# Compressed pages of a decoder step: 16 chunks of 32 pages in two homes, products of 256 columns

## The chip, the core and the metric

The kernel runs on one core of one Trainium2 chip. The metric is device time in microseconds (us) of a whole launch. A core has five engines with an instruction queue each: TensorE (PE; its weight loads are shown as PEld), VectorE (DVE), ScalarE (ACT), GpSimd (POOL) and SyncE (SP). SP computes nothing; it waits and issues transfers (DMA).

## The reference, cut to what matters

One layer of a decoder is computed for 512 prompt positions and for 8 decode requests of 4 positions each. The part at stake is the compressed branch of the decode requests. Every request has 32 pages of 128 old rows of keys and as many of values, found by a page table. Rows are taken in overlapping blocks of 32 with stride 16; each block goes through a small MLP:

```
segs   = x.reshape(b, nseg, 16, g, dh)
blocks = concatenate([segs[:, 0:nc], segs[:, 1:nc+1]], axis=2) + pe
flat   = moveaxis(blocks, 3, 2).reshape(b, nc, g, 32 * dh)
kcmp   = gelu(flat @ w1 + b1) @ w2        # the same for the values, with weights of their own
```

So the first matmul has two halves, one for the even and one for the odd segment of a block. The kernel gets both from three products in place of four: one with the odd segments, one with the even ones, and one of the difference of the segments with the difference of the weights.

## The kernel before, in words

The program is a row of blocks (`with nc.Block()`), each with one instruction list for each engine. Where a block ends, all engines meet before the next block starts. Three blocks matter here.

The **first block** (L509) projects the input: 15 tiles of weights (`t_tile`), each with two halves of 16 PE records, and counts them in `w_used`. SP feeds the weights through a ring of six slots (`wr`), and once slots are free it loads the first pages into them.

The **second block** (L1301) works on the prompt's attention in 16 steps (`PAIRS`; a step is one query head of each group and one tile of 128 queries, with 4 key tiles in the first four steps, then 3, 2 and 1). Between the small matmuls of a step PE is given pieces of the page products as filler. The order is written out by hand in `Parts`: all engines take the same pieces in the same order, 12 before the first step, then 6 in each of the first 14 steps. Where a piece is taken, its engine waits for what the piece needs.

The page products before: a chunk is 16 pages of a request's keys or of its values, 2048 columns of 128 partitions. There are 32 chunks, four a request, and a piece is one of a chunk's three products: 8 matmuls with 128 columns (`parts_pe`, L1032; in fp32 each leaves two records in the trace, so a piece is 16 records). The three products of a chunk lie in one PSUM bank, 6 or 7 in turn. ACT copies the first product to the hidden rows (L1061), DVE adds the other two (L1071, L1073) and then makes the segments' difference for the chunk after next (`diff`, L1011; POOL makes the first two). When a chunk's third product ends, `s_x` counts up.

The pages have four homes of 2048 columns: two for even half-requests (slots 2 and 3 of the ring, and the rows `row`), and two for odd ones (slots 0, 1, 4 and 5). SP loads them page by page, with the page number read from the table into a register, eight numbers at a time (L350). `load_even` (L498) has one transfer of 64 KB for each page and each of keys and values; `load_odd` (L505) has one transfer of 128 KB for both. A request is thus 16 + 32 = 48 transfers, all 8 requests 384, of which 32 are issued in the first block. SP issues in order and waits ahead of each group for the home's chunk to be multiplied.

The **third block** (L1891) projects the dilated branch. Its first six weight units are loaded by SP at the end of the second block.

Of the kernel before, what the change touches and what calls it, by code (L numbers as in the profile page):

```python
# [21 lines left out]
P = 128  # L22
# [3 lines left out]
B = 8  # L26
# [242 lines left out]
def trunk(nc, t):  # L269

    ctx = ExitStack()
    with ctx:
# [3 lines left out]
        def sem(name):  # L276
            return ctx.enter_context(nc.semaphore(name))
# [3 lines left out]
        row = sb("row", [P, R_END])  # L281
# [20 lines left out]
        def ring_slot(wr, u):  # L302
            return wr[:, u % RING, :]
# [65 lines left out]
        wr = sb("wring", [P, RING, UNIT], pR)  # L369
# [108 lines left out]
        s_xl = [sem("even_keys_landed"), sem("even_values_landed"), sem("odd_pages_landed")]  # L478
        s_x = sem("chunk_summed")
# [5 lines left out]
        def chunk_home(c):  # L485
            return cx_even[c % 2] if c // 2 % 2 == 0 else cx_odd[:, c % 2, :]

        def chunk_landed(eng, c):
            eng.wait_ge(s_xl[c % 2 if c // 2 % 2 == 0 else 2], 256 * (c // 4 + 1))
# [4 lines left out]
        def load_even(sp, q, v):  # L494
            for i in range(16):
                if i % 8 == 0:
                    pages = page_numbers(mybir.EngineType.SP, q // 2 * PAGES + 16 * (q % 2) + i, 8)
                sp.dma_start(cx_even[v][:, P * i:P * i + P], page_of(pages[i % 8], v)  # L498
                             ).then_inc(s_xl[v], 16)

        def load_odd(sp, q):
            for i in range(16):
                if i % 8 == 0:
                    pages = page_numbers(mybir.EngineType.SP, q // 2 * PAGES + 16 * (q % 2) + i, 8)
                sp.dma_start(cx_odd[:, :, P * i:P * i + P],  # L505
                             t["cmp_pages"][bass.ds(pages[i % 8], 1), :, :, :].rearrange(
                                 "o v p n -> p (o v) n")).then_inc(s_xl[2], 16)

        with nc.Block() as block:  # L509
            @block.sync  # L510
            def _(sp):
# [29 lines left out]
                sp.wait_ge(sm["w_used"], 16)  # L541
                load_even(sp, 0, 0)
# [5 lines left out]
                load_even(sp, 0, 1)  # L548
# [211 lines left out]
            def _(pe):  # L760
# [53 lines left out]
                for n in range(4):  # L814
# [52 lines left out]
        cxp = sb("cxp", [P, 2, JJ, 2 * SEGP + 2], p2)  # L867
# [8 lines left out]
        cx_diff = (sb("cx_diff", [P, UNIT], p2)[:, :],  # L876
                   cxp[:, :, :, :].rearrange("p v j n -> p (v j n)")[:, 0:UNIT])
# [109 lines left out]
        class Parts:  # L987


            def __init__(self):  # L990
                self.n, self.left = 0, 3 * CHUNKS_FIRST

            def step(self):
                self.left = min(6, 3 * CHUNKS - self.n)

# [6 lines left out]
        def diff(eng, c):  # L1002

            chunk_landed(eng, c)
            if c >= 2:
                eng.wait_ge(s_x, c - 1)
            elif c == 1:

                eng.wait_ge(s_hid, 2)
            x = chunk_home(c).rearrange("p (a e n) -> p a e n", a=16, e=2)  # L1010
            eng.tensor_tensor(cx_diff[c % 2].rearrange("p (a n) -> p a n", a=16),  # L1011
                              x[:, :, 0, :], x[:, :, 1, :], ALU.subtract).then_inc(s_xd if c >= 2 else s_xd2, 1)

        def parts_pe(pe, parts):
            for n in parts:
                c, part = n // 3, n % 3
                kv = c % 2
                if part == 0:
                    chunk_landed(pe, c)
                    if c >= 2:  # L1020
# [5 lines left out]
                x = chunk_home(c).rearrange("p (a e g j m) -> p a e g j m", a=16, e=2, g=G, j=JJ)  # L1026
                d = cx_diff[c % 2].rearrange("p (a g j m) -> p a g j m", a=16, g=G, j=JJ)
                for jj in range(JJ):
                    w, rows = ((w1[:, kv, jj, :], x[:, :, 1, :, jj, :]),
                               (w1[:, kv, JJ + jj, :], x[:, :, 0, :, jj, :]),  # L1030
                               (w_diff[kv][:, P * jj:P * jj + P], d[:, :, :, jj, :]))[part]
                    last = pe.matmul(  # L1032
                        banks[6 + c % 2][:, P * part:P * part + P].rearrange(
                            "p (g a m) -> p g a m", g=G, m=4),
                        w, rows.rearrange("p a g m -> p g a m"), start=(jj == 0), stop=(jj == JJ - 1))
                if part == 2:
                    last.then_inc(s_x, 1)

        def chunk_blocks(c, shift):

            b, h, kv = c // 4, c // 2 % 2, c % 2
            at = 1 + P * h - shift
            return hid[:, b % 2, kv, :, at:at + P].rearrange("p g (m e) -> p g m e", e=2)

        def chunk_product(c, part):
            return banks[6 + c % 2][:, P * part:P * part + P].rearrange("p (g m) -> p g m", g=G)

        def both(x):
            return x.unsqueeze(3).to_broadcast([P, G, 64, 2])

        def parts_act(act, parts):
            for n in parts:
                c = n // 3
                if n % 3 < 2:
                    continue
                b = c // 4
                act.wait_ge(s_x, c + 1)
                if c % 4 == 0 and b >= 2:

                    act.wait_ge(s_tp, group2_at(2 * b - 3, "project") + 1)  # L1060
                act.activation(chunk_blocks(c, 0), both(chunk_product(c, 0)), ACT.Identity,  # L1061
                               bias=bias[:, c % 2:c % 2 + 1]).then_inc(s_xe, 1)

        def parts_dve(dve, ch, parts):
            for n in parts:
                c = n // 3
                if n % 3 < 2:
                    continue
                dve.wait_ge(s_xe, c + 1)
                even = chunk_blocks(c, 0)[:, :, :, 0]  # L1070
                ch.link(dve.tensor_tensor(even, even, chunk_product(c, 2), ALU.add))  # L1071
                x = chunk_blocks(c, 1)
                dve.tensor_tensor(x, x, both(chunk_product(c, 1)), ALU.add).then_inc(s_xa, 1)  # L1073
                if c + 2 < CHUNKS:
                    diff(dve, c + 2)
# [225 lines left out]
        with nc.Block() as block:  # L1301
            @block.sync
            def _(sp):
                for q in range(1, CHUNKS // 2):
                    if q % 2:
                        if q >= 3:
                            sp.wait_ge(s_x, 2 * q - 2)
                        load_odd(sp, q)
                    else:
                        for v in range(2):  # L1310
                            sp.wait_ge(s_x, 2 * q - 3 + v)
                            load_even(sp, q, v)
                sp.wait_ge(s_x, CHUNKS)
                load_units(sp, wr, U_DIL, RING)

            @block.gpsimd
            def _(pool):
                for c in range(2):
                    diff(pool, c)
# [785 lines left out]
        ring = sb("ring", [P, NQ, GB, 512], p4)  # L2105
# [62 lines left out]

        def quad_landed(eng, n):
# [21 lines left out]
        def load_quad(eng, engine, who, n):  # L2191
# [6 lines left out]
            slot = ring[:, n % NQ, :, :]  # L2198
# [89 lines left out]
        def window_pe(pe, gg):  # L2288
# [20 lines left out]
            for j in range(GB):  # L2309
                last = pe.matmul(banks[7][NS * j:NS * j + NS, :], qb[:, GB * gg + j, :],  # L2310
                                 ring[:, n % NQ, j, :], start=True, stop=True)
# [9 lines left out]
        def sel_pe(pe, gg, c):  # L2321
# [4 lines left out]
            for j in range(GB):  # L2326
                last = pe.matmul(banks[4 + c % 2][NS * j:NS * j + NS, :], qb[:, GB * gg + j, :],
                                 ring[:, n % NQ, j, :], start=True, stop=True)
# [7 lines left out]
        def dil_step_pe(pe, gg, c):  # L2336
            n = QAT["dil_k", gg, c]
            quad_landed(pe, n)
            for k in (range(4) if c == 0 else ((c - 1) // 2,)):
                g = 0 if c == 0 else 1 + (c - 1) % 2  # L2340
                at = P * k if c == 0 else 0
                for j in range(GB):
                    last = pe.matmul(banks[(2, 0, 1)[g]][NS * j:NS * j + NS, 0:GLEN[g]],
                                     lq[gg][:, j, g, 32 * k:32 * k + 32],
                                     ring[:, n % NQ, j, at:at + GLEN[g]], start=(k == 0),
# [100 lines left out]
        def values_pe(pe, gg, k):  # L2446
# [12 lines left out]
            for i, (c0, m) in enumerate(turns_of(k)):  # L2459
                for j in range(GB):  # L2460
                    b = GB * gg + j
                    if k < 9:
                        v = ring[:, n % NQ, j, P * i:P * i + P]
# [49 lines left out]
        def dil_values_pe(pe, gg, c):  # L2513
# [10 lines left out]
            for j in range(GB):  # L2524
                v = ring[:, n % NQ, j, :] if c < 9 else dvn[:, j, :]
# [242 lines left out]
        wr7 = sb("wring7", [P, 6, UNIT], p6)  # L2768
# [712 lines left out]
```

## Time and profile before

| | us |
|---|---|
| median of 3 runs | 1702.91 |
| lowest and highest | 1696.1 and 1708.7 |
| the profiled execution, its own time | 1713.18 |
| its span in the trace | 1711.5 |
| PE busy (share of the span) | 1591.7 (93%) |
| DVE busy | 807.6 (47%) |
| ACT busy | 306.7 (18%) |
| POOL busy | 191.8 (11%) |

The span is what the trace covers; the execution's own time is some 2 us more. The profiled execution lies 10 us above the median. In the timeline a row is a run of like instructions: start, length from the first start to the last end, engine (SPq is SP's queue of transfers), line, what is written from what, and how many. The clock is the granted TensorE clock as a share of full speed.

### The profile page before, as it was taken

Reading aid. Unit: us, or ns where it says so; the run is one execution under the profiler, and the core shown is the slowest. Engines: PE = TensorE matmul, PEld = TensorE weight load, DVE = VectorE, ACT = ScalarE, POOL = GpSimd, SP = SyncE. Lnnn points to the kernel's source line nnn. Section 1 sums busy time; section 2 is a strip of 40 time slices with the busy share of each in tenths; the row PEclk is TensorE's granted clock in tenths of the full one; section 3 lists DMA queues with packets and bytes.
Section 4 is the critical chain, followed back from the end, with each engine's and each line's share of the span. In section 5 each row is a group of like instructions: output and inputs, shape, how many; then the busy total and the mean of one; then the engine's idle time right before and its main releaser. Section 6 shows DMA issues by size and latency. Waiting matters only on the chain. (4 is left out here: it accounts for less than half of the span.)

```text
span 1711.5 us, 25862 instructions
## 1 busy us (share of the span) xinstructions
PE 1591.7 (93%) x9452; PEld 1257.3 (73%) x9452; DVE 807.6 (47%) x1757; ACT 306.7 (18%) x830; POOL 191.8 (11%) x333
## 2 busy tenths in 40 slices
PE   8999999999799999998588887889989999999997
PEld 3787888899688887776345555568878888888885
DVE  3532666676545456566513210024667666632334
ACT  2220144434402122324011321100010000000000
POOL 0001300000000000100265564400000000000000
PEclk9999999999899999999699999899999999999999
DMA  9997443444399988823599997955221222222221
GB/s 304 355 339 258 123 129 103 120 121 126 110 344 325 376 309 327 294 77 109 191 326 318 327 315 264 335 207 190 75 74 60 88 75 85 88 74 84 89 74 52
DMA packets 188975, 326.90 MB, mean 191 GB/s; under 512 B 21105, under 2 KB 123058, under 8 KB 187954
## 3 DMA queue, kind: packets, MB, share of 16 engines
q1 hardware_dynamic: 157138, 182.76, 32.5%
q0 software_dynamic: 27104, 129.65, 21.4%
q10 hardware_dynamic: 4608, 12.85, 2.2%
q8 instruction: 75, 1.23, 0.3%
q14 instruction: 50, 0.41, 0.1%
HBM read 307.71 MB, written 109.32 MB: 244 GB/s over the span
## 5 line engine op out<-in xcount | busy, mean ns | idle before, releaser
L1610 PE MATMUL bank<-hT,wring 128*128 128x272 f32 x704 | 181.6, 400 | 1.9 <-PEq L1301 1.2
L2205 POOL DMA_DIRECT2D ring<-in_sel_pages x256 | 139.5, 545 | 227.8 <-issue 163.0
L1610 PEld LDWEIGHTS bank<-hT,wring 128*128 128x128 f32 x704 | 131.0, 192 | 31.6 <-issue 4.6
L2590 PEld LDWEIGHTS bank<-hT,xk 128*128 128x128 f32 x512 | 102.1, 205 | 53.9 <-issue 32.2
L2590 PE MATMUL bank<-hT,xk 128*128 128x272 f32 x512 | 136.7, 423 | 0.0
L2843 PE MATMUL bank<-hT,wring 128*128 128x272 f32 x392 | 95.4, 392 | 0.0
L1032 PEld LDWEIGHTS bank<-wring,w 128*128 128x128 f32 x768 | 89.5, 194 | 8.0 <-issue 7.5
L1032 PE MATMUL bank<-wring,w 128*128 128x128 f32 x768 | 94.3, 279 | 0.0
L2843 PE MATMUL bank<-aT,wring 128*128 128x272 f32 x352 | 85.9, 392 | 0.0
L2843 PEld LDWEIGHTS bank<-hT,wring 128*128 128x128 f32 x392 | 74.5, 190 | 15.4
L324 POOL DMA_DIRECT2D out_new_dil<-in_cache_dil x24 | 15.1, 634 | 559.0 <-DMA out_new_dil<-in_cache_dil 267.9
L2843 PEld LDWEIGHTS bank<-aT,wring 128*128 128x128 f32 x352 | 66.9, 190 | 13.8
L2839 DVE TENSOR_TENSOR wsum<-wring 128x512 f32<-128x512 f32 x35 | 24.0, 687 | 102.8 <-PE bank L2843 100.6
L2843 PE MATMUL bank<-th,wsum 128*128 128x272 f32 x240 | 59.9, 392 | 0.0
L461 PE MATMUL bank<-hT,wring 128*128 128x272 f32 (+1 forms) x240 | 57.5, 393 | 0.3 <-PE bank L452 0.3
L464 PE MATMUL bank<-hT,wring 128*128 128x272 f32 (+1 forms) x240 | 57.4, 392 | 0.0
L461 PEld LDWEIGHTS bank<-hT,wring 128*128 128x128 f32 (+1 forms) x240 | 44.0, 184 | 11.9 <-issue 1.5
L2843 PEld LDWEIGHTS bank<-th,wsum 128*128 128x128 f32 x240 | 45.6, 190 | 9.4
L464 PEld LDWEIGHTS bank<-hT,wring 128*128 128x128 f32 (+1 forms) x240 | 44.2, 184 | 10.8
L1610 PE MATMUL bank<-ht,att 128*128 128x272 f32 x176 | 47.2, 405 | 4.6 <-ACT att L1639 4.6
L2843 PE MATMUL bank<-hT,wsum 128*128 128x272 f32 x184 | 45.9, 392 | 0.0
L1610 PE MATMUL bank<-ht,wring 128*128 128x272 f32 x176 | 45.0, 393 | 0.0
(414 smaller groups left out, 2700.2 us busy)
## 6 DMA issues: line engine op xcount, KB each, us to landing
wring<-in_w SPq DMA_DIRECT2D x147, 512.0 KB, 4.5
out_new_dil<-in_cache_dil POOLq DMA_DIRECT2D x8, 8176.0 KB, 46.4
wring<-in_cmp_pages SPq DMA_DIRECT2D x128, 128.0 KB, 2.3
ring<-in_sel_pages POOLq DMA_DIRECT2D x256, 64.0 KB, 4.4
ring<-in_sel_pages SPq DMA_DIRECT2D x256, 64.0 KB, 4.3
out_new_dil<-in_cache_dil POOLq DMA_DIRECT2D x8, 2032.0 KB, 15.1
ring<-in_dil_k SPq DMA_DIRECT2D x9, 1024.0 KB, 8.0
ring<-in_dil_k POOLq DMA_DIRECT2D x9, 1024.0 KB, 6.6
```

Of the source, the lines that this page charges most:

```text
L324: eng.dma_start(dst[b, 0:w - S, :].rearrange("w c -> (w c)").rearrange("(m a n) -> a m n", a=16, m=m), src[b, S:w, :].rearrange("w c -> (w ...
L461: pe.matmul(banks[n % 2][0:m, 0:HT], w[:, k * P:k * P + m], hT[:, k, 0:HT], start=(k == 0), stop=(k == KD - 1))
L464: last = pe.matmul(banks[2 + n % 2][0:m, 0:HT], w[:, k * P:k * P + m], hT[:, k, HT:NT], start=(k == 0), stop=(k == KD - 1))
L1032: last = pe.matmul(banks[6 + c % 2][:, P * part:P * part + P].rearrange("p (g a m) -> p g a m", g=G, m=4), w, rows.rearrange("p a g m -> p ...
L1610: mm = pe.matmul(product_bank(p, n), w[:, P * k:P * k + P], HH[x][:, k, :], start=(k == 0), stop=(k == 3))
L2205: eng.dma_start(slot[:, j, P * i:P * i + P], t["sel_pages"][bass.ds(page, 1), :, P * kv:P * kv + P].rearrange("o p n -> (o p) n")).then_in ...
L2590: mm = pe.matmul(gate_bank(h), gw[u % 2][:, P * k:P * k + P], hT[:, k, HT * hf:HT * hf + HT], start=(k == 0), stop=(k == KD - 1))
L2839: return dve.tensor_tensor(w[out], w[x], w[y], op)
L2843: mm = pe.matmul(bank, w[:, P * k:P * k + P], b[:, k, :], start=first and k == 0, stop=last and k == k_tiles - 1)
```

## The change

A chunk becomes all 32 pages of a request's keys or of its values: 16 chunks of 4096 columns. A product has 8 matmuls of 256 columns and a bank of its own (6 and 7 in turn by product). A piece is half a product, 4 matmuls (8 records), so that there are again 6 pieces a step, and a chunk a step in place of two. The four homes become two: ring slots 0 to 3 for values, slots 4 and 5 with `row` behind them for keys; for this the ring and `row` are one allocation that lives through the whole kernel, unit u goes to slot (u + 3) mod 6, and later parts of the kernel use the same memory for three of their four gather slots and for their last weight ring. All pages come one by one with 64 KB for keys or values: 64 transfers a request, 512 in all, 64 of them in the first block. The difference of the segments has one home for a chunk, made in two halves.

```diff
-        CHUNKS = 4 * B
-        CHUNKS_FIRST = 4
+        CHUNKS = 2 * B
+        CHUNKS_FIRST = 2
-        cx_even = (wr[:, 2:4, :].rearrange("p u n -> p (u n)"), row[:, 0:2 * UNIT])
-        cx_odd = wr[:, :, :].rearrange("p (h u) n -> p h (u n)", h=3)[:, 0::2, :]
+        cx = (wrx[:, 4 * UNIT:8 * UNIT], wrx[:, 0:4 * UNIT])
...
-        def load_even(sp, q, v):
-            for i in range(16):
...
-        def load_odd(sp, q):
-            for i in range(16):
...
+        def load_chunk(sp, c):
+            for i in range(PAGES):
                 if i % 8 == 0:
-                    pages = page_numbers(mybir.EngineType.SP, q // 2 * PAGES + 16 * (q % 2) + i, 8)
-                sp.dma_start(cx_odd[:, :, P * i:P * i + P],
-                             t["cmp_pages"][bass.ds(pages[i % 8], 1), :, :, :].rearrange(
-                                 "o v p n -> p (o v) n")).then_inc(s_xl[2], 16)
+                    pages = page_numbers(mybir.EngineType.SP, c // 2 * PAGES + i, 8)
+                sp.dma_start(cx[c % 2][:, P * i:P * i + P], page_of(pages[i % 8], c % 2)
+                             ).then_inc(s_xl[c % 2], 16)
...
                 sp.wait_ge(s_ws, 1)
-                sp.wait_ge(sm["w_used"], 16)
-                load_even(sp, 0, 0)
+                sp.wait_ge(sm["w_used"], 15)
+                load_chunk(sp, 0)
                 sp.wait_ge(s_t_read, 14)
                 sp.wait_ge(s_t_readS, 10)
                 sp.dma_start(t["kvT"], kvT[:, :, :]).then_inc(sm["out_done"], 16)
                 sp.dma_start(t["kvS"], kvS[:, :, :]).then_inc(sm["out_done"], 16)
 
-                load_even(sp, 0, 1)
+                sp.wait_ge(sm["w_used"], 19)
+                load_chunk(sp, 1)
...
+        def diff(eng, c, half):
+
+            if half == 0:
+                chunk_landed(eng, c)
+                if c:
+                    eng.wait_ge(s_x, 3 * c)
+            elif c == 0:
 
                 eng.wait_ge(s_hid, 2)
...
+        def part_bank(c, part):
+
+            return banks[6 + (3 * c + part) % 2][:, 0:256]
...
             for n in parts:
-                c, part = n // 3, n % 3
+                c, part, half = n // 6, n // 2 % 3, n % 2
                 kv = c % 2
-                if part == 0:
+                if half == 0 and part == 0:
                     chunk_landed(pe, c)
-                    if c >= 2:
-                        pe.wait_ge(s_xa, c - 1)
-                if part == 2:
+                    if c:
+                        pe.wait_ge(s_xa, 2 * c - 1)
+                if half == 0 and part == 1 and c:
+                    pe.wait_ge(s_xa, 2 * c)
+                if half == 0 and part == 2:
                     if c == 0:
                         pe.wait_ge(s_wd, 2)
-                    hold(pe, *((s_xd, c - 1) if c >= 2 else (s_xd2, c + 1)))
+                    pe.wait_ge(s_xe, c + 1)
+                    hold(pe, *((s_xd, 2 * c) if c else (s_xd2, 2)))
...
-                for jj in range(JJ):
+                for jj in range(4 * half, 4 * half + 4):
...
-                if part == 2:
+                if half:
                     last.then_inc(s_x, 1)
...
+                c = n // 6
+                if n % 6 == 0 and c:
+                    diff(dve, c, 1)
+                elif n % 6 == 3:
+                    dve.wait_ge(s_xe, c + 1)
+                    dve.wait_ge(s_x, 3 * c + 2)
+                    x = chunk_blocks(c, 1)
+                    dve.tensor_tensor(x, x, both(chunk_product(c, 1)), ALU.add).then_inc(s_xa, 1)
+                elif n % 6 == 5:
+                    dve.wait_ge(s_xa, 2 * c + 1)
+                    dve.wait_ge(s_x, 3 * c + 3)
+                    even = chunk_blocks(c, 0)[:, :, :, 0]
+                    dve.tensor_tensor(even, even, chunk_product(c, 2), ALU.add).then_inc(s_xa, 1)
+                    if c + 1 < CHUNKS:
+                        diff(dve, c + 1, 0)
...
-                for q in range(1, CHUNKS // 2):
-                    if q % 2:
-                        if q >= 3:
-                            sp.wait_ge(s_x, 2 * q - 2)
-                        load_odd(sp, q)
-                    else:
-                        for v in range(2):
-                            sp.wait_ge(s_x, 2 * q - 3 + v)
-                            load_even(sp, q, v)
-                sp.wait_ge(s_x, CHUNKS)
-                load_units(sp, wr, U_DIL, RING)
+                for c in range(2, CHUNKS):
+                    sp.wait_ge(s_x, 3 * (c - 2) + 3)
+                    load_chunk(sp, c)
+                sp.wait_ge(s_x, 3 * CHUNKS - 3)
+                load_units(sp, wr, U_DIL, 2)
+                sp.wait_ge(s_x, 3 * CHUNKS)
+                load_units(sp, wr, U_DIL + 2, RING - 2)
```

## Rows read from the trace of the kernel before

**Rows 1.** The page's busy times: engine, us (share of the span), instructions.

```profile
PE 1591.7 (93%) x9452; PEld 1257.3 (73%) x9452; DVE 807.6 (47%) x1757; ACT 306.7 (18%) x830; POOL 191.8 (11%) x333
```

**Rows 2.** Windows of the second block: busy of each engine, clock, DMA share, GB/s.

```profile
173.50:208.30 34.80, 34.80 (x276) 31.82 (x276) 20.29 (x45) 6.73 (x23) 13.31 (x19) 0.92 0.44 122
208.30:451.50 243.20, 234.57 (x2139) 212.17 (x2138) 160.96 (x427) 103.17 (x331) 0.00 (x0) 1.00 0.40 114
451.50:468.30 16.80, 9.33 (x61) 6.11 (x60) 8.03 (x32) 8.05 (x30) 0.00 (x0) 0.63 0.52 188
```

**Rows 3.** Waits of PE, 173 to 468 us: total us, times, longest.

```profile
PE bank L1152 <- DVE att L1235: 7.5, 7, 1.8
...
PE bank L1143 <- PEq L509: 3.1, 1, 3.1
```

**Rows 4.** Timeline of SP's queue, 142 to 432 us: start, length, transfers.

```profile
142.38 10.80 SPq L498 DMA_DIRECT2D wring<-in_cmp_pages  x16
...
159.42 10.98 SPq L498 DMA_DIRECT2D row<-in_cmp_pages  x16
...
172.55 0.44 SPq L556 DMA_DIRECT2D scr_v<-newn  x1
...
188.21 9.79 SPq L498 DMA_DIRECT2D wring<-in_cmp_pages  x16
198.75 8.77 SPq L498 DMA_DIRECT2D row<-in_cmp_pages  x16
209.12 9.69 SPq L505 DMA_DIRECT2D wring<-in_cmp_pages  x16
...
230.04 8.77 SPq L498 DMA_DIRECT2D row<-in_cmp_pages  x16
...
258.89 8.65 SPq L498 DMA_DIRECT2D wring<-in_cmp_pages  x16
268.29 9.29 SPq L498 DMA_DIRECT2D row<-in_cmp_pages  x16
...
296.57 10.17 SPq L498 DMA_DIRECT2D wring<-in_cmp_pages  x16
307.49 10.25 SPq L498 DMA_DIRECT2D row<-in_cmp_pages  x16
...
421.85 10.57 SPq L505 DMA_DIRECT2D wring<-in_cmp_pages  x16
```

**Rows 5.** DMA issues, 150 to 470 us: count, KB each, median us to landing.

```profile
wring<-in_cmp_pages SPq DMA_DIRECT2D x128, 128.0 KB, 2.3
...
wring<-in_cmp_pages SPq DMA_DIRECT2D x119, 64.0 KB, 1.9
```

**Rows 6.** Timeline of PE: last tile, block start, pieces, last chunk, 272-column products.

```profile
159.65 3.83 PE L464 MATMUL bank<-hT,wring 128*24 128x272 f32 x16
...
173.50 3.78 PE L1143 MATMUL bank<-kvT,qaT 64*128 64x512 f32 x8 [3.05 <-PEq L509]
...
335.66 1.95 PE L1032 MATMUL bank<-cxp,con 128*128 128x128 f32 x16
337.54 1.53 PE L1210 MATMUL bank<-obT,v_nat 128*64 128x128 f32 x24
...
435.52 3.84 PE L1032 MATMUL bank<-wring,w 128*128 128x128 f32 x32
...
449.61 1.95 PE L1032 MATMUL bank<-cxp,con 128*128 128x128 f32 x16
...
474.40 2.00 PE L1610 MATMUL bank<-ht,att 128*128 128x272 f32 x8
476.23 2.00 PE L1610 MATMUL bank<-hT,wring 128*128 128x272 f32 x8
```

**Rows 7.** Timeline of POOL and ACT at the first chunks' difference and copy.

```profile
191.11 2.35 POOL L1011 TENSOR_TENSOR cxp<-row 128x1024 f32<-128x1024 f32 x1 [15.28 <-PE bank L894]
...
193.88 0.46 ACT L1061 ACTIVATE hid<-bank,bias 128x256 f32<-128x256 f32 x1
```

More of the change, by code:

```diff
@@ L280, in trunk @@
         con = sb("con", [P, C_END])
-        row = sb("row", [P, R_END])
+        wrx = sb("wring", [P, RING * UNIT + R_END])
+        wr = wrx[:, 0:RING * UNIT].rearrange("p (u n) -> p u n", u=RING)
+        row = wrx[:, RING * UNIT:]
         norm_g = sb("norm_g", [P, 3, KD])
@@ L368, in trunk @@
         p12 = ExitStack()
-        wr = sb("wring", [P, RING, UNIT], pR)
         att = sb("att", [P, 5904], pR)
@@ L990, in __init__ @@
             def __init__(self):
-                self.n, self.left = 0, 3 * CHUNKS_FIRST
+                self.n, self.left = 0, 6 * CHUNKS_FIRST
             def step(self):
-                self.left = min(6, 3 * CHUNKS - self.n)
+                self.left = min(6, 6 * CHUNKS - self.n)
             def take(self, n=None):
@@ L1000, in take @@
                 return range(self.n - n, self.n)
-        def diff(eng, c):
-            chunk_landed(eng, c)
-            if c >= 2:
-                eng.wait_ge(s_x, c - 1)
-            elif c == 1:
-                eng.wait_ge(s_hid, 2)
-            x = chunk_home(c).rearrange("p (a e n) -> p a e n", a=16, e=2)
-            eng.tensor_tensor(cx_diff[c % 2].rearrange("p (a n) -> p a n", a=16),
-                              x[:, :, 0, :], x[:, :, 1, :], ALU.subtract).then_inc(s_xd if c >= 2 else s_xd2, 1)
+        def diff(eng, c, half):
[4 more added lines that the diff above has]
+            elif c == 0:
+                eng.wait_ge(s_hid, 2)
+            x = chunk_home(c)[:, 2 * UNIT * half:2 * UNIT * half + 2 * UNIT].rearrange(
+                "p (a e n) -> p a e n", a=16, e=2)
+            eng.tensor_tensor(cx_diff[:, UNIT * half:UNIT * half + UNIT].rearrange("p (a n) -> p a n", a=16),
+                              x[:, :, 0, :], x[:, :, 1, :], ALU.subtract).then_inc(s_xd if c else s_xd2, 1)
@@ L1065, in parts_dve @@
             for n in parts:
[L1066 to L1075, printed above, removed]
+                c = n // 6
+                if n % 6 == 0 and c:
[12 more added lines that the diff above has]
+                        diff(dve, c + 1, 0)
         def square_act(act, n, kv):
@@ L1303, in _ @@
             def _(sp):
-                for q in range(1, CHUNKS // 2):
-                    if q % 2:
-                        if q >= 3:
-                            sp.wait_ge(s_x, 2 * q - 2)
-                        load_odd(sp, q)
-                    else:
-                        for v in range(2):
-                            sp.wait_ge(s_x, 2 * q - 3 + v)
-                            load_even(sp, q, v)
-                sp.wait_ge(s_x, CHUNKS)
-                load_units(sp, wr, U_DIL, RING)
+                for c in range(2, CHUNKS):
[5 more added lines that the diff above has]
+                load_units(sp, wr, U_DIL + 2, RING - 2)
             @block.gpsimd
             def _(pool):
-                for c in range(2):
-                    diff(pool, c)
+                for half in range(2):
+                    diff(pool, 0, half)
                 pool.wait_ge(s_scr, 48)
@@ L2524, in dil_values_pe @@
             for j in range(GB):
-                v = ring[:, n % NQ, j, :] if c < 9 else dvn[:, j, :]
+                v = quad(n)[:, j, :] if c < 9 else dvn[:, j, :]
                 last = pe.matmul(banks[3][NS * j:NS * j + NS, :],
```

65 lines of the change are left out of this document (31 added, 34 removed).

## The prediction

> **What bounds the kernel now.** I read the page's busy times first: PE is busy for 93% of the span and no other engine for half of it [rows 1]. That is a mean over stages, so I cut out the second block, which the change rewrites. In its 14 steps with page products (208.3 to 451.5 us, 17.4 us a step) PE is busy for 234.6 of 243.2 us at full clock, DVE for 161, and the DMA engines are 40% loaded [rows 2]. PE's waits there are short and on DVE [rows 3]. So PE is the bound, and a cheaper product would show in the time, if nothing else is near.
>
> The busy times leave out SP, which only issues, so the timeline of its queue comes next [rows 4]. Between 188.21 and 230.04 us four groups of 16 loads follow each other with no wait that the products could cause: 41.83 us for 64 loads, **0.654 us a load**, the reads of page numbers included. Groups of 64 KB loads (10.54 and, from 258.89 to 268.29, 9.40 us) and the group of 128 KB loads between take the same time, so it is the issue that costs and not the bytes; a load lands 1.9 to 2.3 us after its issue [rows 5]. From 188.21 to 432.42 us SP issues 336 loads, which at that pace is 220 of 244 us: **SP is occupied for 90%**. PE leads by a little only.
>
> **The products.** A piece of 16 records of 128 columns takes 1.88 us to the next work (335.66 to 337.54), 0.1175 us a record; eight records of 272 columns, with weights of the same size, take 1.83 (474.40 to 476.23), 0.229 a record [rows 6]. By width, 256 columns take 0.215. Before there are 32 × 48 = 1536 records, 180.5 us; after 768, 165.4: a gain of 15 us at best. At worst none, if what is lost at 128 columns (0.1175 against 0.108 by width) grows with the columns or comes back at each piece, of which there are 96 before and after. I take 15, the nearest rows, but it lies on the path only while PE is the bound.
>
> A rule speaks to this. The rows say that a record's cost goes with its columns. The Trainium skill (TensorE: Matmul & The Clock Gate, Back-to-back issue gap) gives 81 ns a matmul at 128 columns and 131 at 512 in a stream with weight loads; by that, as an estimate, 256 columns cost 0.6 of two 128s and the products would gain some 72 us. The rows at 272 columns disagree.
>
> **The first block's end.** All engines start the second block together at 173.5, PE after 3.1 us of waiting at the block's end [rows 3, 6]; SP's last issue ends at 173.0 [rows 4]. After, chunk 0 (32 loads) can start one tile earlier, some 7.3 us (two halves like the row at 159.65), and is issued by about 157. But chunk 1 waits for the last tile, which ends at 159.65 + 3.83 = 163.5. Then 1.0 us to the first load (between groups the queue shows 0.75 and 1.6), 32 loads at this stretch's 10.8 to 11.0 us for 16, so 22.6, and the stores that took 2.6 us behind the loads before (170.4 to 173.0): SP ends at 189.7, the second block starts at 190.2, **16.7 us later**. Nothing lies beside it: the tiles are done, and all engines stand at the meeting. At the pace of 0.654 it is 1.7 less.
>
> **The second block.** Time is counted from its start. Chunk 0's third product needs POOL's second half of the difference (it now waits for the prompt's hidden sums, as chunk 1's did, and ended at 20.0) and, newly, ACT's copy of the first product (ended at 20.8 [rows 7]; twice the columns, so 21.1). With two pieces of 1.8 us behind, chunk 0 is done at 24.8 and its home is free. From there SP issues 14 chunks of 32 loads: 448 × 0.654 = 292.8 us, 20.9 a chunk, where PE needs 17.4. Lead and landing add 1.0 + 1.9 − 0.5 = 2.4. From the first piece of the last chunk to the end of the block it is 468.3 − 435.5 = 32.8 us as before [rows 2, 6].
>
> What is queued behind the waits: PE stands at the first piece of a step until all 32 pages have landed, with that step's attention behind it. DVE stands at the first half of the next difference, at the end of a chunk's pieces, and behind it is the normalising of the next pair, for which PE's transposes wait. So after a landing PE has one or two pieces and then waits for DVE: the difference's half (below 0 nothing, above the 2.35 us that POOL takes for as many columns [rows 7]) comes first; 1.5 us, once at the end, on the path. In the other steps it lies beside SP's issuing, as do the separate banks' waits on `s_xa`. The sum is 24.8 + 292.8 + 2.4 + 32.8 + 1.5 = 354.3 us, against 294.8 before: **59.5 us longer**, and the gain on the products is hidden. The smaller number of ACT and DVE instructions is worth nothing: DVE has a third of its time free, ACT more than half.
>
> Does SP wait as well? It does if a chunk is not multiplied when SP has issued the next one. A chunk lands, takes 16.0 us from first to last piece (435.52 to 451.56, in a step of the shortest kind for attention), and SP is through with the next 18 to 19 us after the landing. PE starts each step after some 4 us of standing: in the last stretch, after longer waits, the granted clock was 0.63, and at the block's start eight score records took 3.78 us [rows 2, 6]. That is the lower of the two levels, 1.2 GHz, for a while; 2 us more a step still fits.
>
> The sections behind, with their moved memory, keep order and waits; the first weights of the third block have the 16.8 us after the last chunk, as before [rows 2], and the output copies on POOL's queue only shift. I cost these at nothing.
>
> **Sum:** 16.7 + 59.5 = 76 us. The profiled execution (1713.2 us, span 1711.5) would come to 1789; it stands 10 us above the median, so from 1702.9 I get **1779 us**. The unknown is the pace: the slowest pair of groups (296.57 to 307.49, 10.92) adds 13 us, the fastest (9.40) takes off 30.
>
> **Rivals.**
>
> 1. *The loads stay hidden* (not slower). The place is SP's queue in the second block, and it decides at 17.4 us for 32 loads, 0.543 a load. Inside the best group it is (8.77 − 0.44) / 15 = 0.555 [rows 4]; so the gaps between groups would have to vanish. For it: those gaps are not the issue itself. Then the later start and the products are left, 16.7 − 15.1: 1705 us, or 1720 without a gain on the products. Beside it stands the Trainium skill (DMA: Bandwidth & Descriptors, Issuing engines are not separate DMA queues): a sequencer's time to start a DMA is usually small relative to the DMA; by that rule the number of loads would hardly count. Here 0.654 us is a third of a landing, and one queue has to issue 32. Chance 0.07.
> 2. *Weights bound the products* (faster). If a record's spacing is that of its weight load, 768 records take 90 us, not 180.5; with rival 1 as well 1703 + 16.7 − 90 = 1629. The 272-column rows speak against it, and with SP as the bound it would not show. 0.03.
> 3. *The two homes make a chain.* If the wait for the probabilities and the lower clock stretch a chunk to 24 us, SP waits for homes: two chunks take 20.9 + 24 plus 2.9 for lead and landing, 23.9 each, 14 × 3.0 = 42 us more: 1821. It decides from 18 us; DVE's 66% load says that it is reached now and then at most. 0.10.
>
> That the change does not do what it says I leave out: widths, homes and loads stand in the diff.
>
> **Range and chances.** The forecast has 0.80, with 1745 to 1800 from the bounds of the pace, the shorter first stretch and a chain now and then. It leaves out the three rivals, 0.20. About 1% is what a measurement of this kernel tells from no change (its runs lie 0.7% apart): faster 0.03 (rival 2), same 0.07 (rival 1), slower 0.90.
>
> **What would show it.** SP's queue after 190 us as an unbroken row of 64 KB loads, 20 to 21 us a chunk; PE and DVE waiting for `wring<-in_cmp_pages` in every step; the second block starting near 190 and lasting some 354 us; 256-column records 0.215 apart; a lower granted clock in the steps. Wrong would be: a pace below 0.55 us a load, a block that starts before 180, or SP waiting for products for most of a step.

## The result, and the profile after

The changed kernel takes 1767.7 us (median of 4 runs, 1759.6 to 1774.6) against 1701.9 before: ratio **1.039 [1.034, 1.044]**, 66 us slower. I had forecast 1779, in a range of 1745 to 1800. The profiled execution after has a span of 1758.0 us, that of before 1711.5; the medians are some 19 us further apart than these two, and where that lies is told below.

The page's busy times after (us, share of the span, instructions), to be read against [rows 1]:

```profile
PE 1591.7 (91%) x8684; PEld 1228.1 (70%) x8684; DVE 803.7 (46%) x1725; ACT 302.6 (17%) x814; POOL 192.4 (11%) x333
```

PE does as much as before in 768 fewer records. What was lost is standing time. The second block, cut as in [rows 2] (the stretch ahead of the block, up to the first released load, the steps, the end; busy of PE, PEld, DVE, ACT, POOL, then granted clock, DMA share, GB/s):

```profile
173.00:187.62 14.62, 0.00 (x0) 0.03 (x1) 0.00 (x0) 0.00 (x0) 0.01 (x1) 0.50 0.37 103
...
187.62:211.50 23.88, 22.04 (x122) 17.68 (x124) 11.57 (x26) 2.11 (x7) 9.56 (x12) 0.91 0.02 3
211.50:507.00 295.50, 252.96 (x1517) 199.00 (x1518) 164.50 (x406) 103.53 (x332) 3.78 (x8) 0.94 0.36 104
507.00:525.40 18.40, 11.12 (x69) 7.40 (x68) 9.30 (x40) 7.85 (x32) 0.00 (x0) 0.66 0.32 115
```

In the first row nothing computes: the engines stand at the meeting while transfers run. In the third row PE is busy for 86% where it was 96%. Its waits after, over the second block (total us, times, longest), to be read against [rows 3]:

```profile
PE bank L1034 <- DMA wring<-in_cmp_pages: 33.5, 11, 7.8
PE bank L1148 <- PEq L501: 17.6, 1, 17.6
PE bank L1170 <- DVE att L1300: 6.9, 3, 4.8
...
PE bank L1034 <- ACT hid L1061: 1.8, 1, 1.8
```

The same view for DVE has the difference of the segments waiting for the same transfers:

```profile
DVE cxd L1006 <- DMA wring<-in_cmp_pages: 47.0, 12, 6.8
```

SP's queue after, against [rows 4] (start, length, transfers):

```profile
134.63 26.70 SPq L498 DMA_DIRECT2D wring<-in_cmp_pages  x32
161.43 0.38 SPq L537 DMA_DIRECT2D out_kvT<-kvT  x1
161.86 2.24 SPq L538 DMA_DIRECT2D out_kvS<-kvS  x1
166.01 18.67 SPq L498 DMA_DIRECT2D wring<-in_cmp_pages  x32
...
186.74 0.44 SPq L549 DMA_DIRECT2D scr_v<-newn  x1
212.42 278.86 SPq L498 DMA_DIRECT2D wring<-in_cmp_pages  x448
491.38 19.23 SPq L339 DMA_DIRECT2D wring<-in_w  x6
```

The row at 212.42 is the picture of the case: 448 loads with no break, 278.86 / 448 = **0.622 us a load**, 19.9 a chunk, where PE's step took 17.4. Most of it is one steady rhythm of SP: the starts of two loads lie 0.525 us apart in the median, and 1.07 after every eighth load, where SP reads the next eight page numbers. That makes 0.59; the other 0.03 are single loads whose issuing took longer. SP waits for nothing inside the row.

PE after, against [rows 6]: the block's start, the longest landing wait, a piece 0.06 us cheaper than before, and the last chunk.

```profile
187.62 3.79 PE L1148 MATMUL bank<-kvT,qaT 64*128 64x512 f32 x8 [17.58 <-PEq L501]
...
233.29 3.50 PE L1034 MATMUL bank<-wring,w 128*128 128x256 f32 x8 [7.75 <-DMA wring<-in_cmp_pages]
236.63 0.60 PE L1170 MATMUL bank<-con,att 128*128 128x128 f32 x4
...
345.52 1.89 PE L1034 MATMUL bank<-cxd,con 128*128 128x256 f32 x8
347.34 0.65 PE L1121 MATMUL bank<-hid,w 128*64 128x255 f32 x4
...
492.91 5.12 PE L1034 MATMUL bank<-wring,w 128*128 128x256 f32 x16 [6.72 <-DMA wring<-in_cmp_pages]
...
525.42 2.15 PE L1611 MATMUL bank<-hT,wring 128*128 128x272 f32 x4 [1.21 <-PEq L1306]
```

The piece at 345.52 gives way after 1.82 us (347.34 − 345.52), where 128 columns took 1.88. Right after the wait of 7.75 us eight records take 3.34 us, not 1.8, since the clock has fallen. The windows of those records and of the stretch behind them have a granted clock of 0.54, near the lower level of 1.2 GHz, and then 1.00:

```profile
233.29:236.63 3.34, 3.34 (x9) 2.66 (x9) 3.34 (x5) 0.00 (x0) 0.00 (x0) 0.54 0.41 116
237.06:246.00 8.94, 8.94 (x52) 7.61 (x51) 5.09 (x9) 3.08 (x5) 0.00 (x0) 1.00 0.38 108
```

So in the two profiles the second block starts 14.1 us later (187.62 against 173.5) and is 42.9 longer (337.8 against 294.9): 57.0. Of the rest, the third block is equal (363.4 and 363.8) and so is everything behind the fourth (582.8 and 583.4). The **fourth block**, in which PE reads the gathered pages, is 286.4 against 295.9. Over all 14 profiles of this study it varies from 281.2 to 302.9 us, while the third keeps to 362.6 to 363.9 and the rest to 582.1 to 584.8. That is where executions of one kernel differ, so what changes there must be read from medians and rates, not from two profiles. One number differs at once, the landing of the gathered pages (KB each, median us from issue to landing). First before, then after:

```profile
ring<-in_sel_pages POOLq DMA_DIRECT2D x256, 64.0 KB, 4.4
ring<-in_sel_pages SPq DMA_DIRECT2D x256, 64.0 KB, 4.3
```

```profile
wring<-in_sel_pages POOLq DMA_DIRECT2D x256, 64.0 KB, 5.1
wring<-in_sel_pages SPq DMA_DIRECT2D x256, 64.0 KB, 5.0
```

### The profile page after: what moved, and what is told of

The parts are those of the page before. It is cut to its first block and busy times, and to the rows that moved or that the text cites. A ratio compares the mean times of both kernels' runs of the same rounds, so it can differ in the third digit from the quotient of the medians.

```text
span 1758.0 us, 24695 instructions
## 1 busy us (share of the span) xinstructions
PE 1591.7 (91%) x8684; PEld 1228.1 (70%) x8684; DVE 803.7 (46%) x1725; ACT 302.6 (17%) x814; POOL 192.4 (11%) x333
## 5 line engine op out<-in xcount | busy, mean ns | idle before, releaser
L1034 PE MATMUL bank<-wring,w 128*128 128x256 f32 x512 | 133.6, 413 | 33.5 <-DMA wring<-in_cmp_pages 33.5
L2213 POOL DMA_DIRECT2D wring<-in_sel_pages x256 | 140.0, 547 | 216.0 <-issue 153.1
L1034 PEld LDWEIGHTS bank<-wring,w 128*128 128x128 f32 x512 | 102.3, 208 | 56.3 <-DMA wring<-in_cmp_pages 39.1
L1006 DVE TENSOR_TENSOR cxd<-wring 128x1024 f32<-128x1024 f32 x30 | 36.6, 1220 | 47.0 <-DMA wring<-in_cmp_pages 47.0
```

Of the source, the lines that this page charges most:

```text
L1006: eng.tensor_tensor(cx_diff[:, UNIT * half:UNIT * half + UNIT].rearrange("p (a n) -> p a n", a=16), x[:, :, 0, :], x[:, :, 1, :], ALU.subt ...
L1034: last = pe.matmul(part_bank(c, part).rearrange("p (g a m) -> p g a m", g=G, m=4), w, rows.rearrange("p a g m -> p g a m"), start=(jj == 0 ...
L2213: eng.dma_start(slot[:, j, P * i:P * i + P], t["sel_pages"][bass.ds(page, 1), :, P * kv:P * kv + P].rearrange("o p n -> (o p) n")).then_in ...
```

## The experiments

Theory: SP's issue of twice as many small loads sets the pace of the second block, and chunk 1's loads hold up its start. Rivals: the two homes make a chain, in which a load waits for its home and the products wait for the load; the wide products or their banks cost something themselves; or the moved memory does.

**Two queues.** POOL issues pages 16 to 31 of every chunk from the third on; the bytes and their number stay.

```diff
-                    load_chunk(sp, c)
+                    load_chunk(sp, c, z=PAGES // 2)
...
+                for c in range(2, CHUNKS):
+                    pool.wait_ge(s_x, 3 * (c - 2) + 3)
+                    if c > 2:
+                        pool.wait_ge(s_xp, 16 * PAGES // 2 * (c - 2))
+                    load_chunk(pool, c, mybir.EngineType.Pool, PAGES // 2)
```

> The changed kernel, but from chunk 2 on pages 16 to 31 are issued by POOL and pages 0 to 15 by SP; bytes, homes, products and the first block as they are. Theory (SP's issue of one load after another bounds the second block, 0.62 us a load, 19.9 us a chunk): 10 us of issue a chunk on each queue, so PE bounds the steps again; the second block falls from 337.6 us to 290 to 305, the kernel from 1768 to between 1720 and 1735. The block's start stays near 187.6. Rival (the two homes make a chain: a chunk is multiplied before its home is loaded, with DVE's difference behind the landing): the steps stay near 19 to 20 us, the kernel within 10 us of 1768. Rival (the bytes in small packets take the time, not the issue): also no change.

1729.5 us, ratio 1.014 [1.010, 1.018]: 42 us of the 66 come back. SP's queue needs 234.65 us for its half and now waits for homes (at 0.622 us a load the issuing alone would be 139); PE's only wait for these pages left is one of 6.4 us:

```profile
211.17 234.65 SPq L502 DMA_DIRECT2D wring<-in_cmp_pages  x224
```

```profile
PE bank L1038 <- DMA wring<-in_cmp_pages: 6.4, 1, 6.4
```

The block starts at 186.1 and takes 294.2 us, the length of before. With the same two homes and the same bytes the loss in the block is gone, so it was the issuing by one engine; the chain of homes is out.

**Chunk 1 later.** Chunk 1 is loaded at the start of the second block instead of at the end of the first.

```diff
-                sp.wait_ge(sm["w_used"], 19)
-                load_chunk(sp, 1)
...
+                load_chunk(sp, 1)
                 for c in range(2, CHUNKS):
```

> The changed kernel, but SP issues chunk 1 at the start of the second block instead of at the end of the first. Nothing else moves, and chunk 1 is wanted only some 24 us into the second block. Theory (SP's 32 loads behind the last tile hold back the meeting of all engines, with nothing beside them): the second block starts near 173.5 in place of 187.6, its length stays near 338 us, and the kernel is 14 us faster, near 1754. Rival (the later start is made good in the block, whose loads are what counts, so the 14 us only move): no change, within 4 us of 1768.

1758.3 us, 1.031 [1.027, 1.036]. The block starts at 173.34 and is as long as in after (338.2):

```profile
174.19 302.34 SPq L498 DMA_DIRECT2D wring<-in_cmp_pages  x480
```

The 32 loads no longer hold up the meeting; the queue has them behind 174.19 without a break, as SP had to stand there anyway until chunk 0 was multiplied. In the profiles that is 14.3 us. The medians differ by 9.4 and the ratios by 13, give or take 11, so the later start is shown by the trace, and its price better by the kernel with both edits, below.

**Before with more loads.** Before, with each transfer of 128 KB cut in two of 64: products, homes and memory as before, 512 loads.

```diff
-                sp.dma_start(cx_odd[:, :, P * i:P * i + P],
-                             t["cmp_pages"][bass.ds(pages[i % 8], 1), :, :, :].rearrange(
-                                 "o v p n -> p (o v) n")).then_inc(s_xl[2], 16)
+                for v in range(2):
+                    sp.dma_start(cx_odd[:, v, P * i:P * i + P], page_of(pages[i % 8], v)
+                                 ).then_inc(s_xl[2], 16)
```

> The kernel before with one edit: each load of an odd half-request is issued as two of 64 KB, so that a request is 64 loads as in the changed kernel, 480 of them in the second block in place of 352. Chunks, four homes, 128-column products and the first block stay. Theory (the number of loads on SP's queue is the cost): 480 loads by 0.62 to 0.65 us are 299 to 314 us where the block had 258 from its first load to its last; the kernel is 40 to 57 us slower than before, 1742 to 1759. Rival (the two large homes or the wide products are the cost): at most 10 us slower.

1743.7 us, 1.021 [1.017, 1.025], with the second block 332.9 us long, 38 more than before. The number of loads alone, without any other part of the change, gives nearly the whole lengthening, and the wait has the same face:

```profile
DVE cx_diff L1012 <- DMA wring<-in_cmp_pages: 61.7, 8, 12.1
```

**Both.** Two queues, and chunk 1 in the second block (POOL issues its second half between the two halves of the first difference).

```diff
-                for half in range(2):
-                    diff(pool, 0, half)
+                diff(pool, 0, 0)
+                load_chunk(pool, 1, mybir.EngineType.Pool, PAGES // 2)
+                diff(pool, 0, 1)
```

> Both edits at once: chunk 1 in the second block, and from chunk 1 on half of each chunk's pages issued by POOL. Theory: the gains add, 14 us from the block's start and 33 to 47 us from the steps, so 1706 to 1721; if PE then gains all of the 15 us on the products, below 1700 and faster than before. Rival (chain of the two homes): near 1754, as with chunk 1 later alone.

1711.7 us, 1.0047 [1.0023, 1.0070]: a further 16 us back. The block starts at 173.73 and takes 292.5 us, 2.4 less than before. Yet the kernel is still slower than before, with nothing left in the first two blocks to say why.

**Narrow products.** The kernel with both, with products of 128 columns again (a piece is one group's product).

```diff
-                for jj in range(4 * half, 4 * half + 4):
+                for jj in range(JJ):
...
-                        part_bank(c, part).rearrange("p (g a m) -> p g a m", g=G, m=4),
-                        w, rows.rearrange("p a g m -> p g a m"), start=(jj == 0), stop=(jj == JJ - 1))
+                        part_bank(c, part)[:, P * half:P * half + P].rearrange("p (a m) -> p a m", m=4),
+                        w, rows[:, :, half, :], start=(jj == 0), stop=(jj == JJ - 1))
```

> e4 (two queues, chunk 1 later) with the width undone: a piece is one group's 8 matmuls of 128 columns in place of 4 of 256; loads, homes and banks stay. Theory now: in the trace of the changed kernel a piece takes 1.82 us to the next work where it took 1.88 before (1.73 against 1.78 ahead of a transpose), so the width is worth 0.06 us a piece, 5 to 6 us over 96; this kernel is 3 to 7 us slower than e4, near 1717. Rival (the 15 us of the prediction, 0.1175 a record against 0.215): 12 to 16 us slower, near 1726.

1719.4 us, 1.0099 [1.0079, 1.0120]: 0.52% or 9 us more than with 256 columns, give or take 5. The timeline of PE has a piece ahead of the same score product with 256 and with 128 columns, in this order:

```profile
347.00 1.89 PE L1036 MATMUL bank<-wring,w 128*128 128x256 f32 x8
348.82 0.41 PE L1159 MATMUL bank<-kcP,qaT 64*128 64x31 f32 x4
```

```profile
330.12 1.95 PE L1036 MATMUL bank<-wring,w 128*128 128x128 f32 x16
332.00 0.41 PE L1159 MATMUL bank<-kcP,qaT 64*128 64x31 f32 x4
```

1.82 against 1.88 us; 96 pieces × 0.06 = 5.8 us. The block is 2.7 us longer in these two profiles. The three readings, 9, 5.8 and 2.7, put the width at some 6 us where nothing else bounds the block; my 15 is above all of them.

**Before with the layout alone.** The shared allocation, the gather slots and the last weight ring as in after, all else as before.

```diff
-        row = sb("row", [P, R_END])
+        wrx = sb("wring", [P, RING * UNIT + R_END])
+        wr = wrx[:, 0:RING * UNIT].rearrange("p (u n) -> p u n", u=RING)
+        row = wrx[:, RING * UNIT:]
...
-        ring = sb("ring", [P, NQ, GB, 512], p4)
+        rest = sb("ring", [P, NQ - 3, GB, 512], p4)
```

> The kernel before with the memory alone changed: ring and row in one allocation that lives throughout, three of the four gather slots of the block behind the dilated projection in it, and the last weight ring too. Chunks, loads, products and order are those of before. Theory of layout (the gathered pages land later in the moved slots: a median of 4.7 to 5.1 us in all four kernels that have them, 4.0 to 4.4 in the two that do not, and that block is bound by transfers): 6 to 12 us slower than before, 1708 to 1714, all of it in that block. Rival (that block only scatters from run to run, 286 to 303 us in six profiles): within 3 us of before.

1714.0 us, 1.0077 [1.0053, 1.0101]: 13 us for memory that I had costed at nothing. The second block is as before (293.9). The gathered pages land in 5.1 and 5.0 us, as in after. The slots begin at byte 121600 of each partition before, and three of the four at 26272 after; the one is a multiple of 256, the other not even of 64.

**Shifted.** The kernel with both, its ring 96 bytes further on: 26368, a multiple of 256 (a gap behind makes 512 bytes in all, so that what follows keeps its place to 512).

```diff
+        sb("gap0", [P, 24])
         wrx = sb("wring", [P, RING * UNIT + R_END])
+        sb("gap1", [P, 104])
```

> e4 with 96 bytes a partition left empty ahead of the ring and 416 behind it, so that the moved gather slots start at 26368 in place of 26272 (before, the gather slots started at 121600; all other tiles keep their place in a 512-byte line). Theory of the address (26272 is no multiple of 64, 26368 and 121600 are): the landings fall back to 4.0 to 4.4 us and the kernel is 6 to 12 us faster than e4, 1700 to 1706. Rival (place does not matter, or sharing does): within 3 us of e4, near 1712.

1705.4 us, 1.0006 [0.9987, 1.0025]: 7 us less than without the gaps, and level with before.

**Stores last.** The shifted kernel, with POOL's 16 output copies, and the small load ahead of them, moved behind its page loads, since chunk 2's loads stood behind them and PE waited for it once.

```diff
+                for c in range(2, CHUNKS):
+                    pool.wait_ge(s_x, 3 * (c - 2) + 3)
+                    pool.wait_ge(s_xp, 16 * PAGES // 2 * (c - 1))
+                    load_chunk(pool, c, mybir.EngineType.Pool, PAGES // 2)
+
                 pool.wait_ge(s_scr, 48)
```

> e7 with POOL's 17 small stores and loads of the second block moved behind its page loads. In e4 PE stood 5.1 us for chunk 2, whose second half POOL issued only behind those stores. Theory: that wait and the slow clock behind it go, 5 to 8 us faster than e7, and the kernel is faster than the one before, 1692 to 1700. Rival (SP's half of chunk 2 is as late): within 2 us of e7.

1705.6 us, 0.9990 [0.9963, 1.0016]: a miss. The wait for chunk 2 is gone, and PE stands nearly as long (5.6 us before the move) in another place, for a reason that the view of the waits does not name:

```profile
PE bank L1038 <- issue: 4.7, 1, 4.7
```

The timelines do: it is the last chunk. These are POOL's last page loads, SP's first weights of the third block beside them, and PE and DVE, which start in the same moment:

```profile
422.47 4.68 POOL L504 DMA_DIRECT2D wring<-in_cmp_pages  x8 [0.65 <-issue]
...
425.93 23.90 SPq L341 DMA_DIRECT2D wring<-in_w  x6
...
431.24 6.00 PE L1038 MATMUL bank<-wring,w 128*128 128x256 f32 x16 [4.70 <-issue]
...
431.23 1.23 DVE L1010 TENSOR_TENSOR cxd<-wring 128x1024 f32<-128x1024 f32 x1 [3.73 <-issue]
```

In the trace the last of the eight loads is issued at 426.61 and lands at 431.15, after 4.5 us, where the first of them took 2.2; PE and DVE waited for it. In the shifted kernel the weights start at 435.54, behind all page loads, and PE does not stand there. So the move brought the weights beside the last pages. That they slowed these is likely, and no run shows it.

**The address by itself.** Two kernels from before: with the layout and the same gaps, and with the gather slots 32 bytes further on (what lies behind them moves by 64).

```diff
+        sb("gap0", [P, 8], p4)
         ring = sb("ring", [P, NQ, GB, 512], p4)
+        sb("gap1", [P, 8], p4)
```

> Before with the memory layout of after, and its ring 96 bytes further on in each partition (gather slots from 26368 in place of 26272). Theory (the address where a gather slot begins is what the layout costs): the time of before within 0.3%, ratio 0.998 to 1.003, and landings of sel_pages near 4.3 us. Rival (it is the sharing of one memory by ring and gather slots, or the order of the six slots): 1.005 to 1.010 as without the shift, landings near 5.0.

> Before with nothing changed but the gather slots, which begin 32 bytes further on (121632 in place of 121600); what lies behind them moves by 64 bytes. Theory (address): 6 to 13 us slower, ratio 1.004 to 1.008, landings of sel_pages near 5.0 us in place of 4.3. Rival (sharing or order): no change, 0.998 to 1.002, landings near 4.3.

With the layout and the gaps: 0.9998 [0.9979, 1.0016]. With 32 bytes: 1712.6 us, **1.0059 [1.0029, 1.0089]**. So sharing the memory costs nothing that these runs tell (within 3 us), and a start that is off by 32 bytes costs 10 us, with 5 and 15 as bounds. Landings are 4.7 and 4.6 us in the first, between the two values, and 5.2 and 5.1 in the second:

```profile
ring<-in_sel_pages POOLq DMA_DIRECT2D x256, 64.0 KB, 5.2
ring<-in_sel_pages SPq DMA_DIRECT2D x256, 64.0 KB, 5.1
```

The landing is a weak sign: over all 14 profiles its medians are 4.0 to 4.7 us on the boundary and 4.5 to 5.2 off it, so they overlap. A window of 250 us in the fourth block has a sharper one. DMA share and GB/s are the last two columns; the rows are, in this order, before, before shifted by 32 bytes, before with the layout, and the shifted kernel with both:

```profile
850.00:1100.00 250.00, 208.14 (x1611) 130.20 (x1612) 40.67 (x68) 45.13 (x86) 140.91 (x252) 0.91 0.93 311
```

```profile
850.00:1100.00 250.00, 208.33 (x1613) 130.49 (x1613) 40.99 (x68) 45.90 (x88) 142.28 (x252) 0.92 0.98 313
```

```profile
850.00:1100.00 250.00, 209.02 (x1654) 129.96 (x1655) 40.72 (x68) 46.35 (x88) 143.87 (x257) 0.93 0.98 317
```

```profile
850.00:1100.00 250.00, 211.09 (x1653) 131.98 (x1645) 40.67 (x68) 45.98 (x88) 145.57 (x257) 0.91 0.93 315
```

For the same GB/s the DMA engines are busier with slots off the boundary: 0.98 / 313 against 0.93 / 311 is 5% more engine time a byte. In all 14 profiles share × 1000 / (GB/s) in such a window is 2.92 to 2.99 where the slots begin on a multiple of 256 and 3.06 to 3.13 where they don't. How far past a multiple of 256 they begin (32, 160 or 224 bytes) makes no difference that these profiles show. That the extra engine time is what lengthens the kernel is argued: the block runs at 93 to 99% of the DMA engines, so as an estimate 4% of its 290 us is some 12 us, near the 10 and 13 that were measured. But in the windows shown the kernels off the boundary move no fewer GB/s, and the lengths of the block in the 14 profiles do not sort by the address.

**After, shifted.** The two shifts of the ring in after itself: 96 bytes (on the boundary) and 64 (off it), with the gaps as above.

> After with the same shift of 96 bytes as in the shifted kernels, nothing else. Theory: the layout's part of the loss goes, 7 to 13 us under after, 1755 to 1761, ratio 1.030 to 1.034. Rival: 1768 as after, ratio 1.037 to 1.041. If the landings of the page loads in the second block go by the address too, the block also gets shorter than 337.8 us; I expect it the same within 2 us, since the issue sets its pace.

> After with the ring 64 bytes further on (gather slots from 26336, as far from a multiple of 64 as in after, 26272), so a repeat of after with another shift than the 96 bytes that brought 1.038. Theory (address, and worth 7 to 13 us in after too): 1768 to 1776 us, ratio 1.039 to 1.043, landings of sel_pages near 5.0 us against the 4.6 of the 96-byte shift. Rival (in after the address is worth nothing, because the second block takes back or hides what the gather block gains): 1.036 to 1.039, the same as with 96 bytes.

96 bytes: 1767.8 us, 1.038 [1.035, 1.041]; 64 bytes: 1772.6, 1.040 [1.038, 1.043]. By the ratios the shift is worth 0.23% or 4 us, give or take 7, so these medians alone do not show it. And 1767.8 is the time of after, not 7 to 13 below it, as I had expected; the 64 bytes came out within what was expected of them. A second miss is the second block: it takes 340.6 and 342.3 us in these two profiles, against 337.8 in after, where I had expected it within 2 us. The rate does show the address: 0.93 / 315 with 96 bytes, 0.96 / 309 with 64, 0.99 / 322 in after. What the better rate gains in after stays between 0 and 10 us.

## Why the prediction was right, and where it was off

One part undone after the other, the ratios split the loss (each difference times 1703 us; the parts add up by the way they are made, and another order could shift some us between them): the issue in the second block **42 us** (1.0387 to 1.0141, ± 10), the late start **16** (to 1.0047, ± 7), the address **7** (to 1.0006, ± 5), 1 left.

**What bounds the kernel** was right: SP, at 90% of its time before, was the next bound, and the change gave it a third more loads: 19.9 us a chunk, where PE's step has room for 17.4. **The sum** was 76 and came to 66, with three sizes off and one step wrong. In the two profiles:

| | forecast | after |
|---|---|---|
| start of the second block, later by | 16.7 | 14.1 |
| block's start to first released load | 25.8 | 24.8 |
| 448 loads | 292.8 | 278.9 |
| last issue to first piece of the last chunk | 1.4 | 1.6 |
| from there to the end of the block | 34.3 | 32.5 |
| block | 354.3 | 337.8 |

- **The pace** was the mis-sized term: 0.654 against 0.622, 14 us. I divided a stretch with four groups by its loads and said that no wait for products was in it. There was one of 0.9 us (row below, SP's waits from 188.3 to 230 us before). Without it the pace is 0.640, and what is left lies in single loads that took longer. Nor is the pace one number: 32 loads took 26.70 us at a DMA share of 0.83 and 18.67 at 0.40. The rhythm is the same in both, 0.52 and 0.53 us in the median; three spacings of 2.7 to 3.3 us make nearly all of the difference.

```profile
SPq L350 <- PE bank L1032: 0.9, 1, 0.9
```

- **The start** fell short by 2.6: the loads took 18.67 where I had 22.6, by a group that ran beside more traffic, and began 2.9 after the last tile's end (163.07) instead of 1.0: the store ahead of them, 2.24 us long, held the queue until 164.10, and the first load came 1.9 us after that. Chunk 0's loads took until 161.33 beside the weights, where I had 157; nothing waited for them.
- **Chunk 0** went as foretold. PE's wait of 1.8 us for ACT's copy is in the waits, and POOL's half of the difference and the copy end 19.0 and 20.1 us after the block's start, against 20.0 and 21.1 in the forecast. Their rows after, to be read against [rows 7]:

```profile
204.27 2.35 POOL L1006 TENSOR_TENSOR cxd<-wring 128x1024 f32<-128x1024 f32 x1 [14.32 <-PE bank L887]
```

```profile
207.04 0.67 ACT L1061 ACTIVATE hid<-bank,bias 128x512 f32<-128x512 f32 x1
```

- **Standing and its clock** came nearly as written: 11 waits of PE for landings, not one in every step, 33.5 us in all, behind one or two pieces DVE's part, and a granted clock of 0.94 in the steps, down from full. The 1.5 us for the difference at the end did not show; from first piece to end it is 32.5, as in before.
- **The products** gained less than the 15 I took, some 6, hidden as said; the range began at 0. That records cost by their columns held: 1.82 / 8 = 0.228 us, where I had 0.215 by width, against 2 × 0.1175. By the figures of the Trainium skill (TensorE: Matmul & The Clock Gate, Back-to-back issue gap) it would, as an estimate, be 0.6 of two; the trace gives 0.97.
- **The failed step**: "The sections behind, with their moved memory, keep order and waits". I put their cost at nothing. They keep order and waits, and the address of the gather slots, 26272, still cost 13 us in before with the layout and 7 in the kernel with both edits; in after itself the rate alone shows it. I looked at who waits for whom and not at where the data lie. The Trainium skill (DMA: Bandwidth & Descriptors, How a descriptor splits into AXI transactions) has a rule that bears on it: a descriptor that does not start on a multiple of 256 bytes costs beats for the bytes ahead of its start. It speaks of reads. The runs show more engine time where pages are written to such starts, and not that beats are its cause. They tell 256 from neither 64 nor 128: the good starts here, 121600 and 26368, are multiples of 256, and the bad ones, 26272, 26336 and 121632, miss all three.

The two kinds of error had opposite signs, which brought the total nearer than its terms: the two blocks were forecast 19 us too long (76 against 57), and some 9 of the 66 lie outside them, for which the sum had no term. That much of the nearness is luck. **The rivals**: the loads did not stay hidden (448 unbroken), the weights did not set the products' cost, and the homes made no chain, since two queues with the same homes bring the block back to 294.2. What is left of the change once its three costs are undone is a draw: 1.0006. The 6 us of the wide products do not show there: PE still stands 5.6 us for chunk 2, and the second block (293.9) is only 1 us shorter than before.

## What to carry to other kernels

Count what an issuing engine does as you count matmuls: an engine without busy time can be the bound, and 32 transfers × 0.6 us a step set the time here while PE had 14% to spare. Where a change moves buffers, compare the starting addresses of the transfers' targets, above all in a stage that lives on DMA. And do not read a small difference from two profiles where one stage alone scatters by 20 us; the rate of that stage (DMA share for the bytes moved) is steadier than its length.

## What the runs showed of the hardware

- Gather slots that begin 32, 160 or 224 bytes past a multiple of 256: 2 to 7% more DMA engine time a byte (3.06 to 3.13 against 2.92 to 2.99), and 10 us of the kernel, 5 to 15, for 32 bytes alone.
- SP starts a 64 KB load every 0.52 to 0.53 us in the median, at a DMA share of 0.40 as of 0.83. At 0.83 three spacings are 2.7 to 3.3 us, so that the mean is 0.83 us a load, against 0.58 at 0.40 (both page loads of after). Why SP stands there is not shown.
- POOL issues the same 64 KB loads as SP, eight in 4.68 us; with half of them on its queue the block takes 294.2 us against 337.8.
